# Two places for an expert's first weight matrix, and a norm product one piece later

**Trace summary.** The page is one execution under the profiler, slowest core; times in us unless marked ns, Lnnn a source line. Parts: engine busy times, 40 slices in busy tenths (PEclk is TensorE's granted clock), DMA queues, the critical chain, the costliest instruction groups (busy, mean ns, idle before and its releaser), DMA issues.

```text
span 1373.4 us, 20310 instructions
## 1 busy us (share of the span) xinstructions
PE 1299.5 (95%) x7861; PEld 696.7 (51%) x7861; DVE 516.0 (38%) x1157; ACT 147.7 (11%) x300; POOL 131.7 (10%) x225
## 2 busy tenths in 40 slices
PE   6999999998999999999999999999989999998996
PEld 4777787843445554445444444444444444444442
DVE  2223799999215322233222222322222322222232
ACT  1012343102222000000000000000000000000000
POOL 0000009970000000000000000000000000000000
PEclk9999999999999999999999999999999999999998
DMA  9952132083337989999999999999999999999993
GB/s 346 320 186 109 60 139 108 30 300 123 123 123 305 399 355 427 424 426 424 426 427 425 426 427 425 424 426 426 425 427 424 424 426 426 425 427 425 424 424 125
DMA packets 68397, 458.68 MB, mean 334 GB/s; under 512 B 11867, under 2 KB 14405, under 8 KB 35582
## 3 DMA queue, kind: packets, MB, share of 16 engines
q1 hardware_dynamic: 55941, 440.55, 77.5%
q10 hardware_dynamic: 8105, 13.08, 2.8%
q0 software_dynamic: 4320, 4.65, 1.0%
HBM read 464.03 MB, written 8.18 MB: 344 GB/s over the span
## 4 chain that ended last, share of the span: by engine, by line
DMA 42%; PE 41%; DVE 14%; issue 1%; ACT 1%; SPq 0%; ACTq 0%; DVEq 0%
DMA wbuf<-in_w 42%; PE bank L1059 15%; DVE reg L1249 9%; PE bank L726 6%; PE bank L859 5%; PE bank L1017 4%; PE bank L1089 4%; PE bank L699 3%; PE bank L672 2%; DVE reg L1144 1%; DMA x_sb<-in_x_prompt 1%; PE bank L1022 1%; PE bank L864 1%; DVE reg L1251 0%; DVE x_sb L1147 0%
## 5 line engine op out<-in xcount | busy, mean ns | idle before, releaser
L1059 PE MATMUL bank<-wbuf,reg 128*64 128x256 f32 x3888 | 455.1, 385 | 40.6 <-DMA wbuf<-in_w 39.7
L1059 PEld LDWEIGHTS bank<-wbuf,reg 128*64 128x64 f32 x3888 | 269.5, 137 | 272.0 <-issue 93.7
L1147 DVE TENSOR_TENSOR x_sb<-x_sb,bank 128x512 f32<-128x512 f32 (+1 forms) x280 | 180.7, 684 | 317.3 <-PE bank L1017 255.6
L1089 PE MATMUL bank<-wbuf,reg 128*64 128x512 f32 x992 | 223.5, 597 | 0.6 <-ACT reg L642 0.5
L726 PE MATMUL bank<-reg,wbuf 128*128 128x288 f32 x768 | 190.1, 406 | 0.0
L726 PEld LDWEIGHTS bank<-reg,wbuf 128*128 128x128 f32 x768 | 144.4, 190 | 38.2
L1089 PEld LDWEIGHTS bank<-wbuf,reg 128*64 128x64 f32 x992 | 66.5, 136 | 155.7 <-issue 136.5
L1017 PE MATMUL bank<-reg 64*128 64x512 f32 x496 | 139.5, 640 | 1.1 <-DVE reg L1531 1.1
L1249 DVE SCALAR_TENSOR_TENSOR reg<-reg,small 128x256 f32<-128x256 f32 x348 | 122.7, 429 | 0.0
L859 PE MATMUL bank<-wbuf,reg 128*128 128x512 f32 x256 | 112.7, 595 | 0.0
L1531 DVE TENSOR_SCALAR reg<-bank,reg 128x512 f32<-128x512 f32 x31 | 23.3, 751 | 210.3 <-PE bank L1089 210.3
(11 more groups left out here) (214 smaller groups left out, 561.6 us busy)
## 6 DMA issues: line engine op xcount, KB each, us to landing
wbuf<-in_w SPq DMA_DIRECT2D x183, 2048.0 KB, 24.5
wbuf<-in_w_in SPq DMA_DIRECT2D x28, 1024.0 KB, 11.9
wbuf<-in_w_out SPq DMA_DIRECT2D x16, 1024.0 KB, 9.9
x_sb<-in_x_prompt ACTq DMA_DIRECT2D x4, 1024.0 KB, 6.3
reg<-in_w SPq DMA_DIRECT2D x2, 2048.0 KB, 22.6
x_rows<-reg ACTq DMA_DIRECT2D x2, 1024.0 KB, 16.1
out<-x_sb SPq DMA_DIRECT2D x4, 512.0 KB, 4.2
reg<-in_cache_k ACTq DMA_DIRECT2D x1, 1024.0 KB, 14.6
```

The source lines that it names most:

```text
L1059: ins = pe.matmul(bank[b][BLK * half_:BLK * half_ + BLK, 0:256], xw[:, 2 * (k % 8) + k // 8, :], w[:, k % (2 * CK) if own else k, 256 * ha ...
L1089: ins = pe.matmul(bank[2 + part_][BLK * half_:BLK * half_ + BLK, :], hT[:, c % 2, c // 2, :], w[:, c, 1024 * half_ + 512 * part_:1024 * ha ...
L1147: return dve.tensor_tensor(out, a, b, ALU.add)
```

**Old kernel.**

| | before |
|---|---|
| time, median of 3 runs | 1379.52 us (1379.5 to 1379.72) |
| the profiled execution, its own time | 1375.34 us |
| span of its profile | 1373.4 us |
| TensorE (PE) busy | 1299.5 us, 95% |
| VectorE (DVE) busy | 516.0 us, 38% |
| ScalarE (ACT) busy | 147.7 us, 11% |
| chain that ended last | DMA 42%, PE 41%, DVE 14% |
| bytes moved | 458.68 MB, mean 334 GB/s |
| from 565 to 1340 us | 421 to 426 GB/s |
| TensorE's wait for weights in the step loop | 39.7 us in 22 waits, the longest 2.3 us |

**Reference program.**

```python
c = causal_depthwise_conv(u_ext, conv_w, conv_b)
c = jax.nn.silu(layer_norm(c, conv_norm_g, conv_norm_b))
...
x = x + jnp.concatenate([c, o], axis=-1) @ w_out
h2 = rms_norm(x, norm2_g)
...
def run_block(args):              # once for each block of an expert's tokens
    rows, e = args
    xb = x_pad[rows]
    hdn = jax.nn.silu(xb @ w1[e]) * (xb @ w3[e])
    return hdn @ w2[e]
```

**Modification.** SyncE loads w1 of step s + 1 ahead of w3 and w2 of step s. w1 of odd steps goes to `next_w[0:2]`, that of even steps to `wbuf[0]`, and the loops of SyncE and TensorE hold two steps a round. Separately, the second of the two layer norm products is issued behind piece 8 of the ten rather than behind piece 7.

```diff
+            def gate(s, odd):
+
+                e = sp.value_load(steps_i[0:1, bass.ds(s, 1)], min_val=0, max_val=NE - 1)
+                for c in (0, 2):
+                    sp.wait_ge(h1_ps if c else w_free[0][1], s - 1)
+                    dst, landed = (next_w[c // 2], next_in[c // 2]) if odd else (
+                        view(wbuf[0], c * CK * GC, 2 * CK * GC), w_in_sem[0][c])
+                    sp.dma_start(dst, weights(0, e, c, 2)).then_inc(landed, 16)
+
+            def others(s):
+                e = sp.value_load(steps_i[0:1, bass.ds(s, 1)], min_val=0, max_val=NE - 1)
+                for b in (1, 2):
+                    expert(b, e, freed(b, s))
+
             with sp.If(2 < n):
-                e = sp.value_load(steps_i[0:1, 2:3], min_val=0, max_val=NE - 1)
-                sp.wait_ge(w_free[0][1], 1)
-                sp.dma_start(view(wbuf[0], 0, 2 * CK * GC), weights(0, e, 0, 2)).then_inc(w_in_sem[0][0], 16)
-                sp.wait_ge(h1_ps, 1)
-                sp.dma_start(view(wbuf[0], 2 * CK * GC, 2 * CK * GC), weights(0, e, 2, 2)).then_inc(w_in_sem[0][2], 16)
+                gate(2, False)
             freed(1, 1)(1)
             sp.dma_start(view(wbuf[1], CK * GC, CK * GC), weights(1, 1, 1, 1)).then_inc(w_in_sem[1][0], 16)
             freed(1, 1)(3)
             sp.dma_start(view(wbuf[1], 2 * CK * GC, 2 * CK * GC), weights(1, 1, 2, 2)).then_inc(w_in_sem[1][2], 16)
             expert(2, 1, freed(2, 1))
+            with sp.If(3 < n):
+                gate(3, True)
             with sp.If(2 < n):
-                e = sp.value_load(steps_i[0:1, 2:3], min_val=0, max_val=NE - 1)
-                for b in (1, 2):
-                    expert(b, e, freed(b, 2))
-            with sp.Fori(3, NSTEP) as s:
-                with sp.If(s < n):
-                    e = sp.value_load(steps_i[0:1, bass.ds(s, 1)], min_val=0, max_val=NE - 1)
-                    expert(0, e, lambda c: sp.wait_ge(w_free[0][c], s - 1) if c < NCH - 1 else sp.wait_ge(h1_ps, s))
-                    for b in (1, 2):
-                        expert(b, e, freed(b, s))
+                others(2)
+            with sp.Fori(1, NSTEP // 2) as i:
+                for s, odd in ((2 * i + 1, True), (2 * i + 2, False)):
+                    with sp.If(s < n):
+                        with sp.If(s + 1 < n):
+                            gate(s + 1, not odd)
+                        others(s)
...
-                if n == 7:
+                if n == 8:
                     pe.wait_ge(ln_red, 2)
                     pe.matmul(bk(6, T), ones, lsum, start=True, stop=True).then_inc(ln_ps, 1)
...
-            def head(s, passes=()):
+            def head(s, passes=(), pair=0, odd=False):
...
-                        own = first and (b, c) in ((0, 0), (0, 1), (0, 2), (0, 3), (1, 0))
+                        own = odd and b == 0 or first and (b, c) == (1, 0)
+                        w = view(wbuf[b], 0, KT, GC)
                         if own:
                             i = c // 2 if b == 0 else 2
                             if c % 2 == 0:
-                                pe.wait_ge(next_in[i], 16)
+                                pe.wait_ge(next_in[i], 16 * (pair + 1))
                             w = next_w[i].rearrange("p (k n) -> p k n", n=GC)
...
                         elif c % 2 == 0:
-                            pe.wait_ge(w_in_sem[b][c], base + 16 * s if b or isinstance(s, int) else base - 16 + 16 * s)
+                            pe.wait_ge(w_in_sem[b][c], base + 16 * (s if b else pair))
...
-                        elif not own:
+                        else:
                             ins.then_inc(w_free[b][c], 1)
...
-            with pe.Fori(2, NSTEP + 1) as s:
-                with pe.If(s < n + 1):
...
+            with pe.Fori(1, NSTEP // 2 + 1) as pair:
+                for s, odd in ((2 * pair, False), (2 * pair + 1, True)):
+                    with pe.If(s < n + 1):
...
```

More of the change, by code:

```diff
@@ L1053, in head @@
                         elif c % 2 == 0:
-                            pe.wait_ge(w_in_sem[b][c], base + 16 * s if b or isinstance(s, int) else base - 16 + 16 * s)
-                        if not own:
-                            w = view(wbuf[b], 0, KT, GC)
+                            pe.wait_ge(w_in_sem[b][c], base + 16 * (s if b else pair))
                         for k in range(CK * c, CK * c + CK):
@@ L1107, in _ @@
             turn_tokens(1)
-            head(1, range(4))
+            head(1, range(4), 0, True)
             n = step_count(pe)
-            with pe.Fori(2, NSTEP + 1) as s:
-                with pe.If(s < n + 1):
[L1112 to L1124, removed]
+            with pe.Fori(1, NSTEP // 2 + 1) as pair:
+                for s, odd in ((2 * pair, False), (2 * pair + 1, True)):
+                    with pe.If(s < n + 1):
+                        with pe.If(s < n):
+                            turn_tokens(s)
+                        turn_hidden(s)
+                        add_up(s - 1, 4)
+                        expert_out(s)
+                        with pe.If(n < s + 1):
+                            add_up(s, 0)
+                            add_up(s, 1)
+                            add_up(s, 5)
+                            add_up(s, 2)
+                            add_up(s, 3)
+                        with pe.If(s < n):
+                            head(s, range(4), pair, odd)
         @block.vector
```

**Estimate beforehand.** TensorE was taken to set the pace around the first change in loading, the loads later. Loads costing 4.0 us less 1.7 us from the norm product made 2.3 us more: 1381.8 us, range 1377.5 to 1384.5 us.

**Outcome.** About level: a run takes 0.33% less time than it did.

| | before | after |
|---|---|---|
| median of 8 runs each | 1378.28 us (1374.46 to 1379.98) | 1374.07 us (1372.66 to 1375.82) |
| ratio | | 0.9967, 95% interval 0.9956 to 0.9978 |
| the profiled execution, its own time | 1375.34 us | 1373.23 us |
| span of its profile | 1373.4 us | 1371.3 us |

The change is faster by 0.33%, 4.2 us between the medians. Three of the eight runs of the kernel before are the three of its own table. The profiled pair lies only 2.1 us apart, because the execution profiled before was one of the quick ones of its kernel.

A forecast was written before the change was run, and what follows sets the result against it.

The forecast's parts named there:

- 4.0 us later: End of the step loop: the last wait moves to w2's second half, so TensorE ends about 4.0 us later.
- Every later transfer comes some 4.5 us earlier: Load stream, about 481.5 to 486 us: w1 of step 3 fills the idle hole, bringing later transfers 4.5 us forward.
- No byte is saved: Load stream: the change removes no traffic; transfers stay at 4.9 us each, six to a step.
- At the end this costs: Loop end: last wait one transfer later in the stream (4.9 us), then half a w2 product (3.6 us) before 28.2 us.
- the loop was said to turn in 29.5 us: Step loop where the loads set the pace: each step takes six transfers of 4.9 us, 29.5 us.
- 1.7 us earlier: Second layer norm product: issued one piece later, its 3.22 us idle shrinks and the next product starts 1.7 us earlier.
- The whole loop shifts by it: From the norm product on, TensorE sets the pace, so the whole loop starts 1.7 us earlier.
- The rival by which the filled hole counts in full and the order costs nothing: Loads: full gain from the hole, no loss at the end, 1373.3 us; faster by over 0.2% was given 0.17.

**Why the prediction was wrong.**

The main cause of the measured gain is the norm product's place, not the loads. With that one line changed the kernel took 1374.14 us, 3.8 us less than the kernel before beside it (ratio 0.9973, 0.9960 to 0.9986), nearly all of the whole change's 0.9967; with the new loads alone it took 1377.59 us, 0.3 us less (ratio 0.9998, 0.9986 to 1.0011). The prediction had it the other way round: 4.0 us lost by the loads, 1.7 us won by the norm, 2.3 us more in all, 1381.8 us. Measured were 1374.07 us, 4.2 us less than before and below the range of 1377.5 to 1384.5 us. Of these 7.7 us between forecast and measurement, 1.2 us lie in the starting point (1379.52 us, a median of three runs, where eight gave 1378.28 us), about 4.3 us in the loads and about 2.1 us in the norm product.

**The loads' "4.0 us later", the largest miss.** It was the sum of two terms: a new order that costs 8.5 us at the end, less a hole in the stream of loads worth 4.5 us. The order held and the other side was too small: the hole is worth more than its length in the one profile that was read, and the second place itself loads quicker, which stood in the sum at nothing. The next three points take them one by one.

**"Every later transfer comes some 4.5 us earlier", mis-sized.** This, the worth of the filled hole, was read off one profile as the time in which the load engines stood idle. By the landings on both sides of the hole the stream fell behind by 5.0 us in that profile, but by 7.7 us in the kernel with two places and the old order of loads, and by 8.7 us with the norm product moved alone. Between two kernels that both use the two places and both end in the old order, of which one fills the hole, the loop differs by 6.8 us (they differ in the norm's place, too, which lies ahead of the loop). The hole ends when TensorE has read the weights that lie in the way, so what holds TensorE up ahead of it makes it longer: the two profiles with the larger hole were granted 0.87 of TensorE's clock between 420 and 447 us, those with 5.0 and 5.2 us 0.94. That this is the reason is argued from these four profiles and was not tested.

It fits the spread of the times, though. In each of three pairs of kernels that differ in the loads, the new loads are the later ones at the low end and the earlier ones at the high end: 1375.03 to 1378.0 us against 1373.85 to 1380.68 us without any other change, 1372.66 to 1375.82 us against 1371.44 to 1376.48 us with the norm product moved, 1375.04 to 1377.08 us against 1374.27 to 1378.54 us with products put into the idle time. That is what would come of new loads that lose where the hole is short and win where it is long, so that the medians show nothing (8 to 29 runs of each kernel; no run tests it apart).

**"No byte is saved", by which the stream's pace was left as it was: missed.** With w1 going to the second place, every other step of the stream turned in 29.44 us on the quickest DMA engine instead of 29.59 us. That makes 1.3 us of the loop, or 1.8 us by the landings. By the times of the kernel with two places in the old order alone (ratio 0.9987, interval 0.9973 to 1.0002) it would not be clear of noise. Why this place is quicker was not tried.

**"At the end this costs", the new order, right in mechanism and size.** The prediction had one transfer more in front of the last wait (4.9 us) and half a w2 product more behind it (3.6 us), 8.5 us in all. After the change the last wait is for the second half of w2 of the step before, with 31.5 us of matmuls behind it instead of 28.2 us. With the old order restored in the last eight rounds alone, the wait is for w1 again, 28.2 us follow, TensorE's last w2 product ends 8.6 us earlier, and the kernel took 1365.56 us where about 1366 was expected. This is the part of the change that eats what the loads give; without it the ratio is 0.9918 (0.9898 to 0.9939), a gain of 0.8% instead of 0.33%. One reading under it was off: the loop was said to turn in 29.5 us, which is its last turn; the turns in its middle take about 30.2 us (695.42 to 725.60 us in the profile before), so a transfer's turn is 5.0 us there.

**The norm's "1.7 us earlier", mis-sized because the clock stood in it at nothing.** It was worth 3.8 us between the medians (1.9 to 5.5 by the interval). The schedule behaved as worked out: in the profile after, the Silu pass ended at 345.6 us where 346.0 was forecast, and the projection's next product started 2.07 us earlier (345.68 against 347.75). What was missed is the clock. The idle time of 3.2 us ahead of the product is at times followed by a stretch at the lower level of TensorE's clock. The kernel before showed none in its profile, but that execution took 1375.34 us, 2.9 us less than the median; with the new loads alone the granted clock was 0.51 from 333 to 336 us and the next product started at 349.30 us, and with two places in the old order it started at 350.81 us, 1.55 and 3.06 us later than without such a stretch. Of three profiles with that idle time two had the low clock behind it; of three with the product moved none had, and of two with products that nothing reads put into the idle time none.

The mean granted clock of each execution (its share of the full clock, averaged over the whole kernel) is on record with its time, and says the same of far more of them. With the loads in the old order, 39 of 64 executions with the idle time had a mean clock below 0.995, and 8 of 24 in which the idle time was gone or filled; 25 of the 64 had 0.992 or less, and none of the 24. With the new loads 5 of 12 with the idle time lay below 0.995, and 2 of 26 without it. In the kernel before, the time goes with this clock: of 29 executions, the 11 at 0.995 or more have a median of 1374.64 us, the 18 below one of 1379.45 us.

A straight line of time against clock, with one slope for the kernel before and for the norm product moved alone, leaves 2.1 us (1.2 to 2.9) for the move at equal clock, out of 3.6 us between the means. So an estimate from these runs is that some 2.1 us of the gain are the schedule, near the 1.7 us forecast, and some 1.6 us the clock. The products that nothing reads leave the schedule as it was (the norm product started at 333.16 us, against 333.33), and at equal clock they are worth 0.4 us (-0.4 to 1.2) out of 1.7 us between the means. By the ratio of the medians they gained 0.11% (interval -0.02 to 0.23%), and with them the new loads went from a ratio of 0.9998 to one of 0.9985. That the low clock goes with the idle time is shown; its share of the gain is an estimate.

The Trainium skill, page "TensorE: Matmul & The Clock Gate", section "HAM oscillation — how this bites in real kernels", tells of a kernel in which the waits between groups of matmuls drop TensorE to half its clock, and puts the cost at half of the throttled time. The traces agree in two of three profiles: the low stretch stands right behind the waiting, at half the clock, and a wait of 3.2 us cost 1.55 and 3.06 us more; in the third the clock stayed up behind the same wait.

**"The whole loop shifts by it", borne out by the whole change.** The loop starts 2.55 us earlier in the profile after, and its length is 897.2 against 896.8 us, since the gains and the loss of the new loads come out even in it. The profile of the norm product moved alone does not show the shift: the loop starts there at 460.99 us, against 460.49 us before, behind more time at the lower clock between 420 and 447 us. There it rests on the times.

**A rival's price came close by luck.** The rival by which the filled hole counts in full and the order costs nothing stood at 1373.3 us, 0.8 us from the measured time. Its mechanism did not happen: the order cost about 8 us, and the gain came from the norm product.

**What to carry to other kernels.**

A prefetch that reorders a saturated stream of loads saves no byte: here it filled one hole, at the start, and what was put forward delayed what was needed sooner, at a cost of some 8 us at the end. Look at which transfer the last wait will be for, count the work behind it, and go back to the order of use some rounds before the end. Read a hole's size in several profiles: here the stream fell behind by 5.0 to 8.7 us at the same place. An idle stretch of TensorE costs more than the schedule says if the clock falls behind it, so look at the granted clock of several executions; one profile at full clock does not rule the fall out.

**What the runs showed of the hardware.**

The 16 DMA engines do not keep pace with each other. In the profile before, the first and the last engine's part of one transfer landed 0.5 us apart at step 2 and 15.1 us apart at step 30; the first engine's steps turned in 29.6 us, the last one's in 30.15 us on most steps. TensorE waits for the last (its wait for w1 ends at 1329.13 us, the last part having landed at 1329.1 us), so the loop runs at its pace, although the mean stays at 425 GB/s with a share of 1.01. The Trainium skill, page "DMA: Bandwidth & Descriptors", section "Why a DMA increments its semaphore by 16 and not by 1", says that the engines of one transfer finish independently and only the full count means that all has landed; the trace agrees, with 15 us between them here.

The half clock comes in stretches elsewhere too. Before the loop, between 423 and 445 us, where TensorE computes the routing in short groups of products, all eight profiles have one. Its place and its length differ from run to run: the granted clock from 420 to 447 us is 0.94 in four of them and 0.87 in the other four. Executions of the kernel before spread over 6.8 us on one chip, and the longer ones have the lower mean clock.
